# Mixing-stage loads on ScalarE's DMA queue, separate rows for the first MLP input, and a new schedule of the MLP weight casts

### Which function is being tuned?

```python
u = rms_norm(h, norm_mix_g)
z = u @ w_in                                  # pool | q | k | v | gate_p | gate_a
pooled = multiscale_pool(z_pool)              # causal windows 2/4/8/16, minus the token
mixed = jnp.einsum("blgc,gcd->blgd", pooled, pool_w).reshape(B, L, POOL_WIDTH)
y_pool = (mixed * pool_scale) @ w_pool_br
y_attn = sliding_window_attention(q, k, v, sinks, rel_bias) @ w_attn_br
merged = jax.nn.sigmoid(z_gp) * y_pool + jax.nn.sigmoid(z_ga) * y_attn
h = h + merged @ w_out
u2 = rms_norm(h, norm_mlp_g)
h = h + jnp.square(jax.nn.relu(u2 @ w_up)) @ w_down
# final rms_norm, meta tokens dropped
```

### Which lines change?

SyncE no longer loads `q`, `ga`, `gp` and `pooled` in the mixing. The same four functions, with the same waits, now stand in ScalarE's program and are issued between its copies. The first tile's MLP input gets four rows of its own (`ub0`, in the place of the used query weights), stored after all four are made. GpSimd waits for the second `pooled` load before it casts the output-projection weights, casts `up0` and not `up3` first, and keeps only two weight pieces (`up3`, `dn0`) in scratch; `dn1`, `dn2`, `dn3` are cast straight to on-chip memory at the end of the mixing.

```diff
-    mlp_s = {... for n in ("up3", "dn0", "dn1", "dn2", "dn3")}
+    mlp_s = {... for n in ("up3", "dn0")}
+    ub0 = S("ub0", [128, 4, D], BF16, 0)
...
 SyncE
-            load_q(0)
             for name in ("ga", "gp"):
                 for h in range(2):
                     store_half(name, nt - 1, h)
-            load_ga(0)
-            load_gp(0)
             store_pooled(nt - 1)
-            load_pooled(0)
             for h in range(2):
                 store_half("q", nt - 1, h)
-            load_q(1)
-            load_gp(1)
             sp.wait_ge(sems["pws"], 8)
-            for b in (0, 1, 3, 2):
...
+            sp.wait_ge(*ev("mm", "fa", 1, 7))
+            sp.wait_ge(*ev("out", "pv", 0, 7))
+            for b in range(TB):
                 x_rows(0, b)
-            load_pooled(1)
             sp.dma_start(out=g2[:], ...)
-            load_ga(1)
             for t in range(1, nt):
-                if t + 1 < nt:
-                    load_q(t + 1)
...
-                if t + 1 < nt:
-                    load_pooled(t + 1)
...
                 for b in range(TB):
                     store_h2(t - 1, b)
-                if t + 1 < nt:
-                    load_gp(t + 1)
                 for b in range(TB):
                     if t == 1:
                         sp.wait_ge(sems["u2_row"], b + 1)
-                        sp.dma_start(out=u2_s[b], in_=ub2[:, b % 2, :]).then_inc(u2_out[b % 2], 16)
                     sp.wait_ge(h2_out[b], 16 * t)
                     x_rows(t, b)
-                if t + 1 < nt:
-                    load_ga(t + 1)
+                if t == 1:
+                    for b in range(TB):
+                        sp.dma_start(out=u2_s[b], in_=ub0[:, b, :]).then_inc(sems["u2_out"], 16)
 ScalarE (load_* as before, with act for sp)
+                    if key == ("ga", nt - 1, 0):
+                        load_q(0)
+                    elif key == ("v", nt - 1, 1):
+                        load_ga(0)
+                        load_gp(0)
+                    elif key == ("de", 0, 7):
+                        load_pooled(0)
+                    elif key == ("q", nt - 1, 7):
+                        load_q(1)
+                        load_gp(1)
+                    elif key == ("ya", 0, 3):
+                        load_pooled(1)
+                    elif key[0] == "me" and key[2] == 0 and t:
+                        load_ga(t)
+                        if t + 1 < nt:
+                            load_q(t + 1)
+                    elif key[0] == "qk" and key[2] == 6 and 0 < t < nt - 1:
+                        load_pooled(t + 1)
+                    elif key[0] == "de" and key[2] == 7 and 0 < t < nt - 1:
+                        load_gp(t + 1)
 VectorE, rows2
-                if t == 0 and b >= 2:
-                    dve.wait_ge(u2_out[b % 2], 16)
-                out = ub2[:, b % 2, :] if t == 0 else ub2[:, b, :]
+                out = (ub2 if t else ub0)[:, b, :]
 GpSimd
+            pool.wait_ge(sems["pooled_in"], 32)
             for h in range(2):
                 cast_half(f"ot{h}", wot[:, :, h * 512:(h + 1) * 512], sems["wot"])
             rsqrt2(0)
-            for name, key in (("up3", ("pv", 1, 7)), ("dn0", ("pv", 2, 5)), ("dn3", ("pv", 3, 3)), ("up1", ("pv", 4, 0)),
-                              ("dn2", ("pv", 4, 6)), ("dn1", ("pv", 5, 3)), ("up0", ("pv", 6, 0))):
+            pool.wait_ge(sems["u2_out"], 64)
+            for name, key in (("up0", ("pv", 2, 0)), ("up3", ("pv", 3, 0)), ("up1", ("pv", 4, 0)), ("dn0", ("pv", 5, 0))):
...
-            pool.wait_ge(*ev("mm", "pv", nt - 2, 7))
+            pool.wait_ge(*ev("mm", "pv", nt - 1, 0))
             cast_mlp("up2", wup[:, 2, 0:6], slice(0, 6))
...
-            load_mlp("dn3", wdn[:, 3])
+            cast_mlp("dn3", wdn[:, 3])
             pool.wait_ge(*ev("mm", "ya", nt - 1, 7))
-            load_mlp("dn2", wdn[:, 2])
+            cast_mlp("dn2", wdn[:, 2])
             pool.wait_ge(*ev("mm", "ot", nt - 1, TB - 1, 1))
-            load_mlp("dn1", wdn[:, 1])
+            cast_mlp("dn1", wdn[:, 1])
```

More of the change, by code:

```diff
@@ L202, in build_program @@
                                  for n in ("q", "ga", "gp", "pooled"))
-    mlp_s = {n: nc.dram_tensor("s_" + n, [128, 8192], BF16).ap() for n in ("up3", "dn0", "dn1", "dn2", "dn3")}
+    mlp_s = {n: nc.dram_tensor("s_" + n, [128, 8192], BF16).ap() for n in ("up3", "dn0")}
     scratch = {"q": q_s, "ga": ga_s, "gp": gp_s}
@@ L330, in build_program @@
                  "rsq2", "u2_row", "tstg", "fss", "fvar", "frs", "final", "g1", "g2", "gfin", "wkv", "wot",
-                 "halo_z", "halo_c", "adds", "xh0", "xh1"]
+                 "halo_z", "halo_c", "u2_out", "adds", "xh0", "xh1"]
         names += sorted({s for s in led.n if s != "mm"})
@@ L336, in build_program @@
         h2_out = [st.enter_context(nc.semaphore(f"h2_out{i}")) for i in range(4)]
-        u2_out = [st.enter_context(nc.semaphore(f"u2_out{i}")) for i in range(2)]
         y_out = [st.enter_context(nc.semaphore(f"y_out{i}")) for i in range(4)]
@@ L392, in store_pooled @@
                 sp.dma_start(out=pooled_s[t], in_=pooled_st[:]).then_inc(sems["pooled_out"], 16)
[L394 to L432, removed]
             def store_h2(t, b):
@@ L480, in _ @@
                     store_half(name, nt - 1, h)
-            load_ga(0)
-            load_gp(0)
             store_pooled(nt - 1)
-            load_pooled(0)
             for h in range(2):
                 store_half("q", nt - 1, h)
-            load_q(1)
-            load_gp(1)
             sp.wait_ge(sems["pws"], 8)
-            for b in (0, 1, 3, 2):
[L491 to L494, removed]
+            sp.wait_ge(*ev("mm", "fa", 1, 7))
+            sp.wait_ge(*ev("out", "pv", 0, 7))
+            for b in range(TB):
                 x_rows(0, b)
-            load_pooled(1)
             sp.dma_start(out=g2[:], in_=gmlp_d.partition_broadcast(128)[:, 0, :]).then_inc(sems["g2"], 16)
-            load_ga(1)
             for t in range(1, nt):
-                if t + 1 < nt:
-                    load_q(t + 1)
-                else:
+                if t == nt - 1:
                     sp.wait_ge(*ev("mm", "qk", nt - 2, 7, 1))
-                    for i in range(2):
-                        sp.wait_ge(u2_out[i], 32)
+                    sp.wait_ge(sems["u2_out"], 64)
                     for b in range(TB):
                         sp.dma_start(out=u2T[:, :, b * 128:(b + 1) * 128], in_=u2_s[b], transpose=True).then_inc(turned2[b], 16)
-                if t + 1 < nt:
-                    load_pooled(t + 1)
-                else:
+                if t == nt - 1:
                     sp.wait_ge(*ev("mm", "yp", nt - 1, 7))
@@ L769, in squares2 @@
                     act.wait_ge(*ev("out", "ot", 0, b, 1))
[L770 to L774, removed]
+                    if b == 0:
+                        act.wait_ge(*ev("mm", "q", nt - 1, 7))
+                    out = ub0[:, b, :]
                 else:
@@ L778, in squares2 @@
                         act.wait_ge(turned2[b], 16 * t)
-                    elif b < 2:
-                        act.wait_ge(u2_out[b], 32)
                     elif b == 2:
@@ L828, in dense_out, with load_q, load_gp, load_ga @@
                     copy_out(key, wpb[:, key[2], key[1] * 512:(key[1] + 1) * 512])
+            def load_q(t):
+                if t == 0:
+                    act.wait_ge(sems["tables"], 5)
+                elif t == 1:
+                    act.wait_ge(*ev("mm", "q", nt - 1, 7))
+                else:
+                    act.wait_ge(*ev("mm", "qk", t - 2, 7, 1))
+                for h in range(2):
+                    act.wait_ge(*half_stored("q", t, h))
+                act.dma_start(out=qT[t % 2][:], in_=q_s[t]).then_inc(q_in[t % 2], 16)
+            def load_gp(t):
+                if t == 0:
+                    act.wait_ge(*ev("mm", "v", nt - 1, 1))
+                elif t == 1:
+                    for h in range(2):
+                        act.wait_ge(*half_stored("q", nt - 1, h))
+                else:
+                    act.wait_ge(*ev("mm", "ot", t - 2, TB - 1, 1))
+                for h in range(2):
+                    act.wait_ge(*half_stored("gp", t, h))
+                act.dma_start(out=gp[t % 2][:], in_=gp_s[t]).then_inc(gp_in[t % 2], 16)
+            def load_ga(t):
+                if t == 0:
+                    for h in range(2):
+                        act.wait_ge(*half_stored("ga", nt - 1, h))
+                else:
+                    act.wait_ge(sems["merged"], 8 * t)
+                for h in range(2):
+                    act.wait_ge(*half_stored("ga", t, h))
+                act.dma_start(out=ga[:], in_=ga_s[t]).then_inc(sems["ga_in"], 16)
+            def load_pooled(t):
+                if t == 0:
+                    act.wait_ge(sems["pooled_out"], 16 * nt)
+                else:
+                    act.wait_ge(*ev("mm", "yp", t - 1, 7))
```

(1 more changed line is left out.)

### Where does the old version spend its time?

How to read it: one execution, slowest core, us unless ns; L and a number is a source line. 1 busy time by engine, 2 the same in 40 slices (tenths; PEclk the granted TensorE clock), 3 DMA queues, 4 the chain that set the end, 5 groups by cost and what they waited for, 6 DMA issues and landing times.

```text
span 1966.4 us, 27225 instructions; the slowest of 8 cores (1946.5 to 1966.4 us)
## 1 busy us (share of the span) xinstructions
PE 1876.6 (95%) x9040; PEld 831.1 (42%) x9040; DVE 649.7 (33%) x1066; ACT 659.4 (34%) x1043; POOL 530.4 (27%) x615
## 2 busy tenths in 40 slices
PE   5999999999898699999999999999999999999998
PEld 3544444444333233333334444444444444444443
DVE  3122211111556487768875011121212011121202
ACT  5333444334443354434541404032231404032220
POOL 3434334432310000000001605243251605243240
PEclk9999999999999899999999999999999999999999
DMA  9935423353486667966667422222221122222201
GB/s 221 182 113 151 140 100 116 108 151 128 97 173 167 135 151 176 237 146 186 185 172 223 174 65 86 65 86 65 86 61 45 50 61 86 65 86 65 86 1 43
DMA packets 115926, 232.52 MB, mean 118 GB/s; under 512 B 64528, under 2 KB 76944, under 8 KB 108944
## 3 DMA queue, kind: packets, MB, share of 16 engines
q1 hardware_dynamic: 100608, 187.20, 30.0%
q0 software_dynamic: 14896, 42.99, 13.4%
q10 hardware_dynamic: 288, 0.59, 0.1%
HBM read 180.43 MB, written 78.64 MB: 132 GB/s over the span
## 4 chain that ended last, share of the span: by engine, by line
PE 88%; DMA 5%; DVE 3%; issue 2%; ACT 1%; SPq 0%; POOL 0%; DVEq 0%; POOLq 0%; ACTq 0%
PE ps L574 61%; PE ps L744 22%; DMA gp<-s_gp 2%; PE ps L701 1%; PE ps L672 1%; DMA s_u<-ub 1%; DMA pooled<-s_pooled 1%; PE ps L714 1%; PE ps L697 1%; DMA s_q<-stage 1%; DVE PTs L951 1%; ACT PT L845 1%; DVE ao L1110 0%; DVE PTs L963 0%; PE ps L683 0%
## 5 line engine op out<-in xcount | busy, mean ns | idle before, releaser
L574 PE MATMUL ps<-u2T,wup 128*128 128x512 bf16 x2048 | 443.5, 379 | 0.0
L744 PE MATMUL ps<-wdn,arena 128*128 128x512 bf16 x2048 | 443.3, 379 | 0.0
L1284 POOL TENSOR_TENSOR arena<-relu 128x512 bf16<-128x512 f32 x256 | 281.5, 1103 | 144.1 <-ACT relu L789 143.4
L574 PEld LDWEIGHTS ps<-u2T,wup 128*128 128x128 bf16 x2048 | 200.4, 98 | 241.6
L744 PEld LDWEIGHTS ps<-wdn,arena 128*128 128x128 bf16 x2048 | 200.4, 98 | 241.6
L789 ACT ACTIVATE relu<-ps 128x512 f32<-128x512 f32 x256 | 152.4, 596 | 277.3 <-PE ps L574 256.1
L845 ACT ACTIVATE PT<-ps 128x1024 bf16<-128x1024 f32 x128 | 123.8, 1019 | 186.5 <-PE ps L672 186.5
L789 ACT ACTIVATE stage<-ps 128x512 bf16<-128x512 f32 x192 | 114.4, 597 | 196.3 <-PE ps L574 194.9
L905 ACT ACTIVATE junk<-xs 128x1024 bf16<-128x1024 f32 x32 | 33.8, 1057 | 416.4 <-DVE xs L1153 416.4
L1153 DVE TENSOR_TENSOR xs<-xs,ps 128x512 f32<-128x512 f32 x64 | 43.9, 686 | 386.1 <-PE ps L744 385.8
L574 PE MATMUL ps<-pooled,wpb 128*128 128x512 bf16 x512 | 127.3, 396 | 23.9 <-DVE ga L1027 17.0
(11 more groups left out here) (104 smaller groups left out, 1561.1 us busy)
## 6 DMA issues: line engine op xcount, KB each, us to landing
xs<-x_own SPq DMA_DIRECT2D x64, 512.0 KB, 8.5
xs<-s_h SPq DMA_DIRECT2D x60, 512.0 KB, 5.0
s_h<-xs SPq DMA_DIRECT2D x32, 512.0 KB, 8.6
out<-xs SPq DMA_DIRECT2D x32, 512.0 KB, 2.6
s_q<-stage SPq DMA_DIRECT2D x16, 512.0 KB, 2.7
s_pooled<-pooled_st SPq DMA_DIRECT2D x8, 1024.0 KB, 5.2
s_ga<-stage SPq DMA_DIRECT2D x16, 512.0 KB, 2.8
s_gp<-stage SPq DMA_DIRECT2D x16, 512.0 KB, 2.9
```

The source lines that it names most:

```text
L574: mm = pe.matmul(o, lhsT=lhs(kc), rhs=rhs(kc), start=(kc == 0), stop=(kc == nk - 1))
L744: mm = pe.matmul(bank(("dn", t, b, hf)), lhsT=arena[:, j * 8 + kc, b * 128:(b + 1) * 128], rhs=wdn[:, j, kc, hf * 512:(hf + 1) * 512], sta ...
L1284: pool.tensor_tensor(out=arena[:, c, :], in0=relu[:, n % 2, :], in1=relu[:, n % 2, :], op=ALU.mult).then_inc(sems["relued"], 1)
```

### How long did it take before?

| | us |
|---|---|
| median of 3 runs (1966.25 to 1967.65) | 1967.48 |
| the profiled execution, its own time | 1967.92 |
| its span, slowest core (core 0) | 1966.4 |
| its fastest core (core 5) | 1946.5 |
| TensorE matmul busy, core 0 | 1876.6 (95%) |
| VectorE busy | 649.7 (33%) |
| ScalarE busy | 659.4 (34%) |
| GpSimd busy | 530.4 (27%) |
| mean DMA rate | 118 GB/s |

### What was expected?

TensorE, 95% busy, was taken to set the time. The sum was 1967.5 - 33 + 7 + 2 = 1943.5 us, less about 5 us from the granted clock: 1938 us, range 1922 to 1955.

### Did it help?

Faster: a run takes 0.5% less time than it did.

The kernel with the change takes 1958.47 us (median) against 1967.65 us for the kernel before in the same comparison: a ratio of 0.995, 95% interval 0.9936 to 0.9965. That is faster, by 0.5%, but outside the range of 1922 to 1955 us and 20 us above the 1938 us that were forecast. Two of its five executions took 2059.57 and 2113.71 us, with a lower granted clock on the cores of one die, and all ratios leave such executions out. The profiled execution's slowest core is now core 3 with a span of 1956.7 us (1960.6 before); core 0, the slowest before, went from 1966.4 to 1950.4 us.

A forecast was written before the change was run, and what follows sets the result against it.

The forecast's parts named there:

- the three late casts have the whole first up-projection to land, so I count nothing: End of the mixing: the casts of dn1, dn2 and dn3 land during the first up-projection, at a cost of nothing.
- Four rows of its own for the first MLP input remove TensorE's 17.0 us wait for the gate product `ga`: Mixing, first MLP input: VectorE stands until row 0 leaves the two-row buffer; four rows remove the 17.0 us wait outright.
- The second load of `pooled` leaves TensorE's path, and the first becomes a new wait, taken as 7 us: Mixing: the second load's 6.9 us wait goes on ScalarE's queue; the first load adds 7 to 17 us, taken as 7.
- Gate loads that no longer come late give most of 10.9 us back: Mixing, waits for PTs: gate loads bypass residual stores and weight casts are fewer and earlier; some of 10.9 us stays.
- In all, 33 us saved: Mixing: the waits of 17.0, 6.9 and 10.9 us sum to 34.8 us, of which 33 were counted as saved.
- Each wait goes back to a transfer: Mixing: TensorE loses time only in a few waits, and each of them goes back to a transfer.
- 2 us for the later output-projection weights: Output-projection weights: they start later with the change, for which 2 us more were allowed.
- 5 us back from the granted clock: After the mixing's waits: the granted clock dips there, and about 5 us were expected back.
- The way to slower, gate loads that come late in all seven later tiles: Seven later tiles: gate loads share DMA engines with stores and casts, 48 us lost, about 1982 us; slower given 0.07.

### Why was the prediction wrong: the late casts were counted as free?

The step that failed is "the three late casts have the whole first up-projection to land, so I count nothing". These casts bring three pieces of the down-projection's weights (`dn1`, `dn2`, `dn3`) from float32 straight to on-chip memory at the end of the mixing. They did land in time: no kernel waited for down-projection weights. What they cost was another transfer. While they ran, the load of the first block of the second tile's rows (512 KB) took 39.0 us, where it took just under 20 us before. ScalarE stood 26.8 us before the squares of these rows and meanwhile copied no up-projection chunk out of PSUM, and TensorE waited 15.4 us on the slowest core and then ran at a lower granted clock (0.84 in the next 10 us). **This is the main cause of the small gain.** With two of the three casts merely issued later, behind the loads of the rows, the kernel took 1941.4 us instead of 1958.5: the step cost 17 us. With the three pieces cast into DRAM scratch during the mixing again and reloaded as bf16 it took 1942.2 us. Put alone on the kernel before, the late casts made it slower, 1975.9 against 1967.6 us.

Why they crowd it out: for the same 720 packets and 10.49 MB of five weight pieces, the casting queue held all engines for 53.6 us, where the same pieces as plain reloads held them for 31.4 us. The rows' own queue used about the same time as before, 11.8 against 10.8 us. The Trainium skill, "DMA: Bandwidth & Descriptors", section "Queues, rings and completion order", states that each DMA engine takes turns between the queues it has work for, a whole packet at a time. The trace agrees: in 18 us of the casts the engines served 176 packets of the casting queue and 175 of the rows' queue, with 91.9% and 9.5% of their time, so longer packets on the one slow the other. That the casts crowd out the rows is shown by the runs; that it is by the length of their packets is read from these lines, and no run changed that length alone.

The other steps, point by point:

- **Four rows of its own for the first MLP input remove TensorE's 17.0 us wait for the gate product `ga`: right.** That part alone took 1951.8 us against 1967.6, and the wait was gone on all cores.
- **The second load of `pooled` leaves TensorE's path, and the first becomes a new wait, taken as 7 us: right.** It measured 8.0 us on the slowest core (5.6 to 8.2 over all). With that load returned to SyncE it was 3.8 us on the slowest core, because the store ahead of it took 11.0 us.
- **Gate loads that no longer come late give most of 10.9 us back: right for the core that was read.** These are TensorE's waits for `PTs`, VectorE's sums of the attention weights. From 480 us on they fell from 13.4 to 4.4 us on core 0. Which part of the change did it stays open. With three pieces cast late and SyncE's loads as before they were 6.0 us on core 0; with ScalarE's loads and these pieces staged again, at other moments, 4.6 on the slowest core.
- **In all, 33 us saved: right for the core that was read, too much for the one that ended last.** In the profiled executions core 0 saved 32.9 us of these waits; core 3, which set the new time, 27.6, and 23.4 came back as new waits.
- **Each wait goes back to a transfer: not all.** Nine short waits for `ao`, VectorE's scaled attention output, made up 8.8 us on core 0 before, and such waits were 9.6 us after the change.
- **2 us for the later output-projection weights: none seen.** No core lists a wait for them.
- **5 us back from the granted clock: about right on the core that was read.** Its mean rose from 0.985 to 0.991 on core 0, where the same 9040 matmuls kept TensorE busy 1876.6 us before and 1871.2 after, 5.4 us less. On core 3 it was only 1.0 us (1874.8 to 1873.7); the new wait for the relu copies brings a dip of the clock of its own.
- **The way to slower, gate loads that come late in all seven later tiles: did not happen.** The waits for `PTs` were 4.3 to 4.6 us in total on every core.

### What carries over to other kernels?

A transfer that has time to land is not free: ask which other transfers are in flight meanwhile, and which in-order engine stands behind them. A cast taken out of an uncritical phase and put at a phase's turn meets the stores and reloads that link the two phases; issue it behind them, which here took one moved block of code and gave 17 us. Where a change has several parts, price each on more than one core, as another core can be the slowest afterwards, and test the largest part alone: here the four rows by themselves, at a median of 1951.8 us, beat the 1958.5 of all parts together.

### What did the runs show of the hardware?

- The queue that brought five weight pieces held the engines 53.6 / 31.4 = 1.7 times as long when three of the five were cast from float32 to bf16 on the way as when all five were plain bf16 reloads, with the profile counting the same bytes for both. A DMA share near 1 at 162 to 194 GB/s instead of 328 to 415 is its mark.
- With ScalarE's copies stopped, TensorE ran on for 13.7 us, eight up-projection chunks of 1.73 us in eight PSUM banks, before it stood. So ScalarE's 4.7 us wait for the same rows in the kernel before, and 6.9 us with the three pieces staged again, did not show in TensorE's time, while 26.8 us did.
- While TensorE stood for 15.4 us its granted clock fell to 0.50, the lower of its two levels (1.2 GHz), and it was 0.84 on average in the next 10 us; with two of the casts issued later it stayed at 1.00 through the same stretch.
